# Input norm as a product with diagonal roots, first projection by halves, chunk products one job later

### Which function is being tuned?

```python
h = _rmsnorm(x, norm1[l])            # x * rsqrt(mean(x*x) + eps) * gain
proj = h @ w_in[l]                   # q, k, v, u (512 columns) and gates
q = _rope(_rmsnorm(q, q_norm[l]))
k = _rope(_rmsnorm(k, k_norm[l]))
y_attn = _dilated_attention_mixer(q, k, v) @ w_attn_branch[l]
y_ssm = _s5_mixer(u, lam_re[l], ...) @ w_ssm_branch[l]
mixed = gates[:, :, 0] * y_attn + gates[:, :, 1] * y_ssm
x = x + mixed @ w_out[l]
x = x + _moe(_rmsnorm(x, norm2[l]), ...)   # 32 experts, top 4
```

### What does the change do?

The rows of x are no longer normed before the transposes. VectorE makes a diagonal matrix of the reciprocal roots for each half of the rows, TensorE multiplies the raw rows by it (which transposes and scales them), and VectorE, in place of ScalarE, moves each bank to hT and multiplies the gain in as a column. The gain arrives as 8 rows of 128 (no longer as a broadcast to 128 rows) and is transposed on TensorE. The root is taken for each half of the rows as soon as its squares are summed. The product for u goes over the first half of the contraction for all four column blocks, then over the second; the first weight slot comes free after the first half. The chunk products and the squares of q and k stand at other places in `steps`.

```diff
--- before.py
+++ after.py
@@ -125,7 +125,9 @@
         Vd = part(gT_flat, 3072, 1024).rearrange("p (k r c) -> p k r c", k=NDK, r=2)
         Vt = [part(CT_flat, 1024 + 1024 * i, 1024).rearrange("p (k r c) -> p k r c", k=NDK, r=2) for i in range(2)]
         qkT = qkT_flat.rearrange("p (n t) -> p n t", n=12)
-        gain1 = part(qkT_flat, 0, D)
+        gain_rows = part(qkT_flat, 0, P)[0:KT, :]
+        gain_col = part(qkT_flat, P, KT)
+        diag = part(qkT_flat, 2 * P, 2 * P).rearrange("p (t n) -> p t n", t=TT)
         Bn = part(qkT_flat, D, 1024).rearrange("p (r k c) -> p r k c", r=2, k=NDK)
         Btmp = part(qkT_flat, 2 * D, 1024).rearrange("p (v k c) -> p v k c", v=2, k=NDK)
         rtmp = [part(qkT_flat, 2 * D + 512 * i, 512).rearrange("p (k r j) -> p k r j", k=4, r=2) for i in range(2)]
@@ -143,7 +145,7 @@
         YA_BANK, YS_BANK, XO_BANK, X1T_BANK = (6, 7, 0, 1), (2, 3, 4, 5), (0, 1, 6, 7), (2, 3, 4, 5)
         S = {n: sem(n) for n in (
             "x_low x_high ident_in lam_in bn_in bt_in c_in rope_in cols_in gain1_in x_back moe_in bias_in bias_parts "
-            "sq_done std_done h_ready hT_trans hT_copy uT_done uT_copy dt_ready mag_ready rows_ready "
+            "sq_done std_done gain_trans diag_ready hT_trans u_half hT_copy uT_done uT_copy dt_ready mag_ready rows_ready "
             "sin_ready par_ready coef_ready coef_stored coef_back fb_zero fb_ready table_fwd table_bwd w_ready "
             "u2_ready proj_done proj_copied s1_done rin_done rout_done v_dense v_copied k_done t_copied y_done "
             "qk_sq qk_ms qk_std qk_ready qkT_done qkT_copied scores_done "
@@ -202,8 +204,8 @@
         n_job += 1
 
         freed = {}
-        for n in (0, 1):
-            freed[n] = (S["uT_done"], 2)
+        freed[0] = (S["u_half"], 1)
+        freed[1] = (S["uT_done"], 2)
         for c in range(5):
             for n in ((U_QKV + 2 * c, U_QKV + 2 * c + 1) if c < 4 else (U_QKV + 8,)):
                 freed[n] = (S["proj_done"], JOB_QKV[c, 1] + 1)
@@ -221,12 +223,12 @@
         steps = []
         for j in range(10):
             steps.append(("qkv", j // 2, j % 2))
-            if 2 <= j < 6:
-                steps += [("s1", 2 * (j - 2)), ("s1", 2 * (j - 2) + 1)]
-            if j in (4, 5):
-                steps.append(("qk_square", j - 4))
-            if j == 5:
-                steps.append(("qk_std", 0))
+            if 3 <= j < 7:
+                steps += [("s1", 2 * (j - 3)), ("s1", 2 * (j - 3) + 1)]
+            if j == 4:
+                steps.append(("qk_square", 0))
+            if j == 6:
+                steps += [("qk_square", 1), ("qk_std", 0)]
             if j == 9:
                 steps.append(("v_copy", 0))
         steps += [("gate", 0), ("qkT", 0), ("qkT", 1)]
@@ -409,8 +411,9 @@
             sp.dma_start(pchain[:, 480:800], consts["powers"]).then_inc(S["lam_in"], 16)
             for f in range(CH):
                 sp.dma_start(xs[NJ * (f % 2):NJ * (f % 2) + NJ, f // 2, :], x_rows[f]).then_inc(S["x_high" if f // 2 else "x_low"], 16)
-            sp.dma_start(gain1, a["norm1"][0:1, :].to_broadcast([P, D])).then_inc(S["gain1_in"], 16)
-            sp.dma_start(ident[:, :], consts["ident"]).then_inc(S["ident_in"], 16)
+                if f == 1:
+                    sp.dma_start(ident[:, :], consts["ident"]).then_inc(S["ident_in"], 16)
+                    sp.dma_start(gain_rows, a["norm1"][0].rearrange("(k n) -> k n", k=KT)).then_inc(S["gain1_in"], 16)
 
             def load_unit(n):
                 if n >= PRO:
@@ -547,17 +550,14 @@
                 if t:
                     act.wait_ge(S["sq_done"], t)
                 nc.scalar.activation(square, xs[:, t, :], ACT.Square, accum_out=ss[:, t:t + 1]).then_inc(S["sq_done"], 1)
-            act.wait_ge(S["std_done"], 1)
-            nc.scalar.activation(rstd[:, :], rstd[:, :], ACT.Sqrt).then_inc(S["std_done"], 1)
+                act.wait_ge(S["std_done"], 2 * t + 1)
+                nc.scalar.activation(rstd[:, t:t + 1], rstd[:, t:t + 1], ACT.Sqrt).then_inc(S["std_done"], 1)
             act.wait_ge(S["rows_ready"], 1)
             nc.scalar.activation(pchain[:, 11 * 160:13 * 160], pchain[:, 5 * 160:7 * 160], ACT.Exp).then_inc(S["mag_ready"], 1)
             act.wait_ge(S["rows_ready"], 2)
             nc.scalar.activation(pchain[:, 13 * 160:15 * 160], pchain[:, 7 * 160:9 * 160], ACT.Sin)
             nc.scalar.activation(pchain[:, 15 * 160:17 * 160], pchain[:, 7 * 160:9 * 160], ACT.Sin, scale=0.5).then_inc(S["sin_ready"], 1)
 
-            for b in range(4):
-                act.wait_ge(S["hT_trans"], b + 1)
-                copy(hT[:, 2 * b:2 * b + 2, :], banks[b][:, :]).then_inc(S["hT_copy"], 1)
 
             act.wait_ge(S["coef_ready"], 1)
             for t in range(CH):
@@ -781,16 +781,25 @@
             V.tensor_tensor(T1, LR, LR, ALU.mult)
             link(V.tensor_tensor(T2, LI, LI, ALU.mult))
             link(V.tensor_tensor(DEN, T1, T2, ALU.add))
+            def row_scale(t):
+
+                dve.wait_ge(S["sq_done"], t + 1)
+                V.tensor_scalar(rstd[:, t:t + 1], ss[:, t:t + 1], 1.0 / D, EPS, ALU.mult, ALU.add).then_inc(S["std_done"], 1)
+                dve.wait_ge(S["std_done"], 2 * t + 2)
+                link(V.reciprocal(rstd[:, t:t + 1], rstd[:, t:t + 1]))
+                if t == 0:
+                    dve.wait_ge(S["ident_in"], 16)
+                V.tensor_scalar(diag[:, t, :], ident[:, :], rstd[:, t:t + 1], None, ALU.mult).then_inc(S["diag_ready"], 1)
+
+            row_scale(0)
             V.reciprocal(DEN, DEN)
-
-            dve.wait_ge(S["sq_done"], TT)
-            V.tensor_scalar(rstd[:, :], ss[:, :], 1.0 / D, EPS, ALU.mult, ALU.add).then_inc(S["std_done"], 1)
-            dve.wait_ge(S["std_done"], 2)
-            link(V.reciprocal(rstd[:, :], rstd[:, :]))
-            dve.wait_ge(S["gain1_in"], 16)
-            for t in range(TT):
-                V.scalar_tensor_tensor(out=xs[:, t, :], in0=xs[:, t, :], scalar=rstd[:, t:t + 1], in1=gain1,
-                                       op0=ALU.mult, op1=ALU.mult).then_inc(S["h_ready"], 1)
+            dve.wait_ge(S["gain_trans"], 1)
+            V.tensor_copy(gain_col, banks[6][:, 0:KT])
+            row_scale(1)
+            for b in range(4):
+                dve.wait_ge(S["hT_trans"], b + 1)
+                V.tensor_tensor(hT[:, 2 * b:2 * b + 2, :], banks[b][:, :].rearrange("p (k t) -> p k t", k=2),
+                                gain_col[:, 2 * b:2 * b + 2].unsqueeze(2).to_broadcast([P, 2, SEQ]), ALU.mult).then_inc(S["hT_copy"], 1)
 
             dve.wait_ge(S["sin_ready"], 1)
             link(V.tensor_tensor(both(15), both(15), both(15), ALU.mult))
@@ -1216,25 +1225,30 @@
         def _(pe):
             mm, transpose = nc.tensor.matmul, nc.tensor.transpose
             pe.wait_ge(S["ident_in"], 16)
+            pe.wait_ge(S["gain1_in"], 16)
+            transpose(banks[6][:, 0:KT], gain_rows, ident[0:KT, 0:KT]).then_inc(S["gain_trans"], 1)
             for t in range(TT):
-                pe.wait_ge(S["h_ready"], t + 1)
+                pe.wait_ge(S["diag_ready"], t + 1)
                 for b in range(4):
                     for kk in range(2):
-                        ins = transpose(banks[b][:, P * (2 * kk + t):P * (2 * kk + t + 1)],
-                                        xs[:, t, P * (2 * b + kk):P * (2 * b + kk + 1)], ident[:, :])
+                        ins = mm(banks[b][:, P * (2 * kk + t):P * (2 * kk + t + 1)],
+                                 xs[:, t, P * (2 * b + kk):P * (2 * b + kk + 1)], diag[:, t, :], start=True, stop=True)
                     if t == TT - 1:
                         ins.then_inc(S["hT_trans"], 1)
 
-            for s in range(2):
-                pe.wait_ge(slot_full[s], 16)
-            for m in range(4):
-                for kt in range(KT):
-                    if m == 0 and kt % 2 == 0:
-                        pe.wait_ge(S["hT_copy"], kt // 2 + 1)
-                    ins = mm(banks[4 + m // 2][:, SEQ * (m % 2):SEQ * (m % 2) + SEQ],
-                             unit(kt // 4)[:, kt % 4, P * m:P * m + P], hT[:, kt, :], start=kt == 0, stop=kt == KT - 1)
-                if m % 2:
-                    ins.then_inc(S["uT_done"], 1)
+            for half in range(2):
+                pe.wait_ge(slot_full[half], 16)
+                for m in range(4):
+                    for kt in range(4 * half, 4 * half + 4):
+                        if m == 0 and kt % 2 == 0:
+                            pe.wait_ge(S["hT_copy"], kt // 2 + 1)
+                        ins = mm(banks[4 + m // 2][:, SEQ * (m % 2):SEQ * (m % 2) + SEQ],
+                                 unit(half)[:, kt % 4, P * m:P * m + P], hT[:, kt, :],
+                                 start=kt == 0 and m % 2 == 0, stop=kt == KT - 1, skip_group_check=True)
+                    if half and m % 2:
+                        ins.then_inc(S["uT_done"], 1)
+                if half == 0:
+                    ins.then_inc(S["u_half"], 1)
```

### What did one profiled run look like?

One profiled execution on the slowest core, in us unless ns is written; L12 is line 12 of the kernel. 1 busy time (PEld: TensorE's weight loads), 2 busy tenths in 40 slices (PEclk: granted clock), 3 DMA queues, 4 the chain that ended last, 5 costly groups with the idle time before them and its releaser, 6 DMA issues.

```text
span 1212.9 us, 14522 instructions
## 1 busy us (share of the span) xinstructions
PE 1140.8 (94%) x5772; PEld 533.8 (44%) x5772; DVE 419.7 (35%) x816; ACT 202.7 (17%) x382; POOL 61.5 (5%) x70
## 2 busy tenths in 40 slices
PE   5999998999999999999989899999998989999996
PEld 4456887844443334333334333334343433333332
DVE  7959774344222222222222222222222222222222
ACT  4313443211111111111111111111110111011100
POOL 3940000011000000000000000000000000000000
PEclk9989998998999999999999999999999999999999
DMA  9824233688999999999999999999999999999995
GB/s 337 270 84 160 73 137 138 210 309 330 409 429 428 427 428 427 428 430 427 430 428 428 429 427 428 428 429 428 428 428 428 428 428 428 430 427 428 427 427 208
DMA packets 48728, 444.29 MB, mean 366 GB/s; under 512 B 7984, under 2 KB 10160, under 8 KB 23632
## 3 DMA queue, kind: packets, MB, share of 16 engines
q1 hardware_dynamic: 47968, 441.39, 87.9%
q10 hardware_dynamic: 720, 2.36, 0.8%
HBM read 442.42 MB, written 1.31 MB: 366 GB/s over the span
## 4 chain that ended last, share of the span: by engine, by line
PE 60%; DMA 34%; DVE 3%; ACT 1%; issue 1%; SPq 0%; ACTq 0%; DVEq 0%
PE bank L1506 23%; DMA ring<-w_gate_up 19%; DMA rest<-w_gate_up 10%; PE bank L1522 9%; PE bank L1353 5%; PE bank L1469 4%; PE bank L1476 4%; PE bank L1320 3%; DMA rest<-w_down 3%; PE bank L1402 2%; PE bank L1513 2%; PE bank L1396 1%; DMA ring<-coef_rows 1%; PE bank L1307 1%; PE bank L1609 1%; DMA coef_rows<-rest 1%
## 5 line engine op out<-in xcount | busy, mean ns | idle before, releaser
L1506 PE MATMUL bank<-ring,rest 128*64 128x512 f32 x1440 | 335.7, 606 | 17.1 <-DMA ring<-w_gate_up 17.0
L1506 PEld LDWEIGHTS bank<-ring,rest 128*64 128x64 f32 x1440 | 102.9, 139 | 226.5 <-issue 183.2
L538 ACT ACTIVATE rest<-bank 128x256 f32<-128x256 f32 (+3 forms) x188 | 90.3, 496 | 538.4 <-PE bank L1513 306.0
L1522 PE MATMUL bank<-ring,rest 128*64 128x512 f32 x736 | 168.1, 598 | 0.0
L1506 PE MATMUL bank<-rest 128*64 128x512 f32 x480 | 118.7, 605 | 14.7 <-DMA rest<-w_gate_up 14.7
L1112 DVE COPY rest<-bank 64x512 f32<-64x512 f32 x30 | 20.5, 683 | 295.4 <-PE bank L1522 295.4
L1104 DVE CAST rest<-rest 96x64 bf16 (+1 forms) x30 | 5.7, 191 | 293.0 <-PE bank L1506 293.0
L696 ACT ACTIVATE rest<-rest 64x512 f32<-64x512 f32 x60 | 37.4, 624 | 339.9 <-DVE rest L1087 339.9
L1469 PE MATMUL bank<-rest 128*128 128x128 f32 x516 | 91.2, 307 | 1.3 <-DVE rest L1077 1.3
L1469 PEld LDWEIGHTS bank<-rest 128*128 128x128 f32 x516 | 70.5, 200 | 43.7 <-issue 39.6
L1522 PEld LDWEIGHTS bank<-ring,rest 128*64 128x64 f32 x736 | 48.7, 136 | 85.1 <-issue 81.4
(11 more groups left out here) (276 smaller groups left out, 839.3 us busy)
## 6 DMA issues: line engine op xcount, KB each, us to landing
ring<-w_gate_up SPq DMA_DIRECT2D x96, 2048.0 KB, 25.5
ring<-w_down SPq DMA_DIRECT2D x48, 2048.0 KB, 28.7
rest<-w_gate_up SPq DMA_DIRECT2D x32, 2048.0 KB, 25.5
rest<-w_down SPq DMA_DIRECT2D x15, 2048.0 KB, 28.7
ring<-w_in SPq DMA_DIRECT2D x19, 1024.0 KB, 8.7
ring<-w_out SPq DMA_DIRECT2D x4, 1024.0 KB, 6.9
rest<-b_tr SPq DMA_DIRECT2D x1, 2048.0 KB, 17.2
ring<-coef_rows ACTq DMA_DIRECT2D x1, 2048.0 KB, 13.8
```

The lines of the kernel that those rows point to most:

```text
L538: copy = lambda o, i, **k: nc.scalar.activation(o, i, ACT.Copy, **k)
L1506: ins = mm(banks[4 + ch][CAP * half:CAP * half + CAP, :], here[:, kt, CAP * b:CAP * b + CAP], slot(q, kt)[:, D * half + 512 * ch:D * half ...
L1522: ins = mm(banks[7][CAP * half:CAP * half + CAP, :], acT[:, kt, :], w[:, 512 * half:512 * half + 512], start=kt == 0, stop=kt == KT - 1)
```

### How fast was the old version?

| | |
|---|---|
| median of 3 runs | 1213.61 us (1213.36 to 1214.83) |
| profiled execution, its own time | 1214.67 us |
| its span | 1212.9 us |
| mean granted TensorE clock | 0.982 of full speed |
| PE (TensorE matmul) busy | 1140.8 us, 94% |
| DVE (VectorE) busy | 419.7 us, 35% |
| ACT (ScalarE) busy | 202.7 us, 17% |
| POOL (GpSimd) busy | 61.5 us, 5% |
| HBM read and written | 442.42 MB and 1.31 MB, 366 GB/s over the span |

### What did the forecast say?

TensorE was to set the pace until about 119 us, ScalarE and VectorE just behind; +1.7 - 2 - 0.3, about -0.6 us, carried one for one into the expert stage, gave 1213.0 us, range 1208.5 to 1217.5.

### Faster or slower?

Change in run time: +0.38%.

The changed kernel takes 1218.94 us (median of 7 executions, 1214.16 to 1220.78) against 1214.23 us for the kernel before, measured beside it: a ratio of 1.0038 with a 95% interval of 1.0023 to 1.0053. It is slower by 4.7 us. The traces behind these readings are one execution of each kernel: a span of 1218.1 us after, 1212.9 us before.

The account below looks back on a forecast made before the run.

Parts of the forecast that it names:

- the sum: Up to the second q and k transposes: +1.7 later chunk products, -2 slack, -0.3 store landing, about -0.6 us.
- the early arrival: At the second q and k transposes TensorE arrives some 5 us early and waits for VectorE.
- the other end: Idle stretches before job 0 and the transposes lower the clock, 2 us each; no VectorE slack: 1217.5 us; slower, chance 0.31.
- slower end: Lowered clock behind both new idle stretches, 2 us each, and no VectorE slack: 1217.5 us; slower, chance 0.31.
- the later chunk products: Last chunk products before VectorE's q and k chain: one more job ahead, waits removed, ending about 1.7 us later.
- two idle stretches: New TensorE idle time before job 0 and before the second q and k transposes, each costing 2 us through the clock.
- 0.3 us less for the store: Ahead of job 0 the coefficient store's landing was entered as -0.3 us.
- The faster end: VectorE's slack before the second q and k transposes exceeds 4 us, giving 1209 us; faster, chance 0.36.
- VectorE's slack: VectorE's spare time in its q and k chain before the second transposes: estimated 1 to 3 us, entered as 2.
- the 3.6: Product for u starts some 3.6 us sooner through diagonal roots and VectorE moving the banks; becomes idle time before job 0.

### Why was the prediction wrong?

The forecast was no change, 1213.0 us with a range up to 1217.5; the kernel measured 1218.94 us, 4.7 us more than before. The main cause is the new order of TensorE's work, in which the chunk products of the state space part stand one job (a q, k or v product of 7.1 us) later. VectorE's chain for q and k is ready 28.4 us after the last chunk products, whatever the order. TensorE's own work between them and the second set of q and k transposes, which needs that chain, shrank from 29.6 to 23.0 us. So TensorE waits 5.51 us there, and then works at half its clock. With the new order alone the kernel took 1218.77 us against 1213.40 for the kernel before, the same loss; with the front part alone (norm, diagonal products, product for u) it took 1215.12 us, 1 to 2 us more than before; and with the whole change, but with six products in that wait whose results nobody uses, it took 1215.23 us. The mean granted clock over all executions tells the same: 0.979 and 0.980 for the two kernels with the wait, 0.983 for the other two and for the kernel before.

- The step that failed: the sum foresaw the early arrival and the wait of some 5 us, but priced the idle time as idle time and kept the lowered clock only as the way to the other end. In the trace with the new order alone, the second set of q and k transposes starts at 119.94 us, where it also stood before, and 15 us later TensorE is 4.35 us late, all of it from slower work: the transposes of that set take 2.92 us, where full speed gives about 1.9 (2.56 for 16 instructions before), and the next gate job (one part of the product for the gates) 9.53 us instead of 7.17. With the whole change the delay there is 6.1 us: 2.5 us by VectorE's later end, 3.6 us by the clock. The kernel before had shown that there is a price: behind waits of 1.94 and 0.82 us a job took 9.11 us instead of 7.13. The prediction counted that as a gain to be had and forgot to charge it for the longer wait that it forecast itself. Of TensorE's two levels (2.4 and 1.2 GHz) the grant of 0.50 from 120 to 130 us in the trace of the new order alone is the lower one throughout. The Trainium skill, page "TensorE: Matmul & The Clock Gate", section "HAM oscillation — how this bites in real kernels", says that waits between bursts of matmuls take the array back to the low clock, so that the next burst starts slow; the traces agree, and feeding the array in the wait kept the grant at 1.00.
- The slower end was also added up wrong. Its own terms are 1.7 us for the later chunk products, no slack, 2 us for each of two idle stretches and 0.3 us less for the store: +5.4 us, which is 1219.0 us and not 1217.5. The faster end has the same fault: a slack of 4 us gives -2.6 us, 1211.0 and not 1209. That 1219.0 is near the measured time is in part luck: the clock behind the second wait cost 3.6 us and not 2, and the slack was 1.1 us and not zero.
- That the chunk products one job later remove two waits and a slow job, 4.8 us in all, and put 7.13 us more ahead of the last of them was read rightly. The forecast was that they end 1.7 us later; with the order alone they ended 1.1 us later, and 0.6 us later counted from the start of job 0. What the forecast left out is that the wait of 0.82 us stood between the two groups of a pair of chunk products, which worked for 1.15 + 1.98 us where a pair now takes 2.09.
- VectorE's slack was estimated at 1 to 3 us and entered as 2. It was 1.1 us: q and k were ready at 118.72, and the second transposes began near 119.9.
- The product for u was to start 3.6 us sooner; it started 1.55 us sooner (16.15 against 17.70). The prediction gives no working for the 3.6. Products with the diagonal at the price of the transposes that they replace would give it (9.92 + 3.65 + the 0.50 us of before = 14.1 us), but 16 of them took 6.39 us and show as 32 instructions, where 16 transposes took 3.65 us.
- The product ended 2.5 us sooner and ScalarE's wait for the store of the state space coefficients ate that, as forecast. With the wait moved behind ScalarE's second copy, the idle time before job 0 was 0.69 us instead of 4.49. What was overlooked is that the front part makes job 0 later than before (34.62 against 33.52; the sum had 0.3 us sooner): the store started at 25.21 instead of 23.07, since VectorE waits 2.0 us for the banks and moves them before it goes on with the coefficients, 2.16 us later than before. Jobs 0 to 3 behind the idle 4.49 us took 29.99 us, against 27.73 with TensorE kept busy there. So the last chunk products came 3.5 us late: 1.1 by job 0, 1.8 by the slower stretch from there on, and 0.6 by the order.

Put right, the sum is 3.5 (last chunk products) - 1.1 (slack) + 3.6 (clock) = +6.0 us, and the first expert product came 6.0 us late. The span kept 5.2 us of it, the median 4.7. In the medians the whole change costs no more than the order alone, though in its trace the last chunk products end 2.4 us later than with the order alone (93.86 against 91.43); the intervals of the two ratios are too wide to show such a difference.

### What carries over to other kernels?

When a change makes TensorE arrive early at a wait that another engine ends, nothing is won by it, and the idle time is to be charged with the lowered clock behind it: look in the profile for the work after an existing wait and use its slowdown as a first price. Here that was 2.0 us behind waits of 1.94 and 0.82 us, and the wait of 5.5 us cost 3.6 and 4.35 us. Find the engine that ends the wait and ask what releases its chain. Then compare the length of that chain with TensorE's own work from the release to the wait: a job moved ahead of the release leaves that work, and the difference turns into idle time (28.4 against 23.0 us here, where 29.6 had covered it). In an engine that goes through its work in order, look at which wait stands between a product and its copy before you count a product's earlier end as a gain.

### What did the runs show of the hardware?

- Nearly the same idle time (5.50 or 5.51 us) had very different prices in three traced executions: the first gate job behind it took 7.17, 8.82 and 9.53 us, and only the transposes right behind it were the same, 2.92 us each time. The executions that were not traced agree in part: with the new order alone the two fastest (1216.27 and 1216.60 us) had mean clocks of 0.983 and 0.982, the other four (1218.72 to 1219.94 us) 0.977 to 0.980. But it is not the only source of spread: with TensorE kept busy in both waits the executions still lay between 1212.38 and 1217.54 us, the three slowest at 0.984 or 0.985.
- Six products whose results nobody uses, 5.32 us of TensorE time in a wait of 5.5 us, made the kernel about 3 us faster (1.0014 instead of 1.0038 times the kernel before; the two intervals overlap by 0.0001).
- A float32 product of 128 rows with a diagonal is not as cheap as a transpose of the same tile: 6.39 us for 16 against 3.65 us for 16, both at a granted clock of 1.00. In the five traced kernels with such products 16 of them took 5.33 to 6.57 us; why they differ is not shown.
